# A two-layer hybrid decoder step: joins spread one block per chunk, a residual fetch moved behind two weight pairs, norm sums moved among the logits, search rounds moved

## The diff under test

The eight blocks of the two joins beside a channel mixer are taken one per chunk: the update in chunk `at[n]`, the scaling and low part one chunk later (`GU_LAG`), the addition of the squares one more later; the unrolled part of the gate-and-up product grows from 5 pairs to 8 (half 0) and 7 (half 1), and the narrow sums and spreads on TensorE move with it. The store of the residual in the first of these mixers moves to after the seventh pair. In the output product of layer 1 of half 0, the fetch of the residual comes after weight pairs 1 and 2 instead of before pair 1. The sums of one norm (`hidden_post(0, 1)`) move from before the attention of half 1 to after its second block of logits. One round of the search moves from the second down product to the first.

```diff
--- before.py
+++ after.py
@@ -443,7 +443,8 @@
         GAIN_POST = ((G_MIX_POST, 0), (G_FFN_POST, 0), (G_MIX_POST, 1), (G_FFN_POST, 1))
         GAIN_PRE = ((G_FFN_PRE, 0), (G_MIX_PRE, 1), (G_FFN_PRE, 1))
         OUT_AT = ((0, 1), (2,), (3,), (4,), (5,), (6,), (7,), (), ())
-        GU_AT = {1: (0, 1), 2: (2,), 3: (3, 4), 4: (5,), 5: (6, 7)}
+        GU_AT = ((1, 2, 3, 5, 6, 7, 9, 10), (1, 2, 3, 4, 5, 6, 7, 8))
+        GU_LAG, SQ_LAG, GU_PAIRS = 1, 3, (8, 7)
         V_AT = {0: (), 1: (0,), 2: (1, 2), 3: (3,), 4: (4, 5), 5: (6,), 6: (7,)}
         ROWS_OF = 5
 
@@ -785,12 +786,14 @@
                 if g:
                     sp.wait_ge(S("z_rows"), 2)
                     sp.dma_start(outs["new_sgu_v_sample"][0].rearrange("b t d -> (b t) d"), ZO[:]).then_inc(S("st_out"), 16)
-                else:
-                    sp.wait_ge(S("a_lo"), 8 * a_at_(0, "gate") + 8)
-                    sp.wait_ge(S("x0_out"), 32)
-                    for q in range(2):
-                        sp.dma_start(XT[q][:], x0_dram[:, 4 * q:4 * q + 4, :]).then_inc(S("first_in"), 16)
-                rest(phase("oo", g))
+                    rest(phase("oo", g))
+                    return
+                some(phase("oo", g), 1, 3)
+                sp.wait_ge(S("a_lo"), 8 * a_at_(0, "gate") + 8)
+                sp.wait_ge(S("x0_out"), 32)
+                for q in range(2):
+                    sp.dma_start(XT[q][:], x0_dram[:, 4 * q:4 * q + 4, :]).then_inc(S("first_in"), 16)
+                rest(phase("oo", g), 3)
 
             def store_rows(g):
                 for k, _, w in tiles(g):
@@ -820,9 +823,9 @@
             gated(0)
             ph = phase("gu", 1, 0, 0)
             head(ph)
-            some(ph, 1, 4)
+            some(ph, 1, 7)
             store_resid(2)
-            rest(ph, 4)
+            rest(ph, 7)
             head(phase("dn", 1, 0, 0))
             rest(phase("dn", 1, 0, 0))
             channel(1, 0, (1,))
@@ -985,7 +988,7 @@
                 x_hi, x_lo = (a_hi, a_lo) if ph.g or ph.layer == 0 else (b_hi, b_lo)
                 first = 0
                 if between:
-                    first = 5
+                    first = GU_PAIRS[ph.g]
                     pe.wait_ge(S("a_lo"), 8 * a_at_(ph.g, 2 * ph.layer) + 8)
                     for local in range(2 * first):
                         def ready(k):
@@ -1294,6 +1297,8 @@
                         if t < 2:
                             mm = pe.matmul(PS[:, 2 * x, P * t:P * t + P], IDB[:], MCB[:], start=False, stop=True)
                         mm.then_inc(S("qk_mm"), 1)
+                        if g and t == 4 and z == 1:
+                            hidden_post(0, 1)
                     elif kind == "tr":
                         if kk == 0:
                             pe.wait_ge(S("p_norm"), 8 * t + 4 * z + 4)
@@ -1544,7 +1549,6 @@
             down(phase("dn", 0, 0, 0))
             gate_up(phase("gu", 0, 0, 1))
             down(phase("dn", 0, 0, 1))
-            hidden_post(0, 1)
             attend(1)
             attend_sample()
             pe.wait_ge(S("exps"), 8)
@@ -1562,18 +1566,18 @@
                 (2, 0): lambda: hidden_pre(1, 0),
                 (3, 4): lambda: hidden_root(1, 0)})
             gate_up(phase("gu", 1, 0, 0), {
-                (0, 6): lambda: hidden_post(0, 2),
-                (1, 3): lambda: hidden_spread(0, 2),
-                (8, 0): lambda: hidden_pre(0, 2),
-                (9, 0): lambda: hidden_root(0, 2)})
+                (0, 4): lambda: hidden_post(0, 2),
+                (1, 2): lambda: hidden_spread(0, 2),
+                (GU_AT[1][7] + SQ_LAG, 4): lambda: hidden_pre(0, 2),
+                (GU_AT[1][7] + SQ_LAG + 1, 6): lambda: hidden_root(0, 2)})
             down(phase("dn", 1, 0, 0))
             gate_up(phase("gu", 1, 0, 1))
             down(phase("dn", 1, 0, 1))
             gate_up(phase("gu", 0, 1, 0), {
-                (0, 7): lambda: hidden_post(1, 1),
-                (1, 4): lambda: hidden_spread(1, 1),
-                (8, 0): lambda: hidden_pre(1, 1),
-                (9, 0): lambda: hidden_root(1, 1)})
+                (0, 4): lambda: hidden_post(1, 1),
+                (1, 2): lambda: hidden_spread(1, 1),
+                (GU_AT[0][7] + SQ_LAG, 4): lambda: hidden_pre(1, 1),
+                (GU_AT[0][7] + SQ_LAG + 1, 6): lambda: hidden_root(1, 1)})
             down(phase("dn", 0, 1, 0))
             gate_up(phase("gu", 0, 1, 1))
             down(phase("dn", 0, 1, 1))
@@ -1976,7 +1980,7 @@
                         wait(act, S("free_d1"), ph.base["d", 1] + i + 1)
                         act.activation(flat(HR[:, 0, ds(i, 1), 0:T[g]]), TT[:, 1, 0:T[g]], ACT.Copy).then_inc(S("h_hi"), 1)
                 warm(ACT.Silu)
-                loop(ph, take, early, 5 if aside else 0, aside)
+                loop(ph, take, early, GU_PAIRS[g] if aside else 0, aside)
 
             def down(ph, mp):
                 g = ph.g
@@ -2169,17 +2173,20 @@
 
             def channel_aside(g, s):
 
+                at = GU_AT[1 - g]
+
                 def aside(c):
                     if c is None:
                         if (g, s) == (0, 2):
                             act.wait_ge(S("x0_out"), 64)
+                        return
+                    for n in range(NB):
+                        if at[n] + GU_LAG == c:
+                            hidden_block(g, s, n)
+                    if c == at[7] + SQ_LAG:
+                        root(r_at("pre", g, s), g)
                         warm(ACT.Silu)
-                        return
-                    for n in GU_AT.get(c, ()):
-                        hidden_block(g, s, n)
-                    if c == 7:
-                        root(r_at("pre", g, s), g)
-                    if c == 9:
+                    if c == at[7] + SQ_LAG + 1:
                         keep_root(g, s)
                 return aside
 
@@ -2267,7 +2274,7 @@
                         pool.tensor_tensor(flat(HR[:, 1, ds(i, 1), 0:T[g]]), TT[:, 1, 0:T[g]],
                                            flat(HR[:, 0, ds(i, 1), 0:T[g]].bitcast(F32)), ALU.subtract).then_inc(S("h_lo"), 1)
 
-                first = 5 if aside else 1
+                first = GU_PAIRS[g] if aside else 1
                 for i in range(first):
                     turn(i, ph, i + 1)
                 with pool.Fori(first, ph.iters - 1) as i:
@@ -2296,9 +2303,12 @@
 
             def channel_aside(g, s):
 
+                at = GU_AT[1 - g]
+
                 def aside(c):
-                    for n in GU_AT.get(c, ()):
-                        resid_lo(g, s, n, z_home(g, s, n))
+                    for n in range(NB):
+                        if at[n] + GU_LAG == c:
+                            resid_lo(g, s, n, z_home(g, s, n))
                 return aside
 
             def in_stage(g):
@@ -2783,8 +2793,6 @@
                 else:
                     dve.wait_ge(S("w_used"), phase("dn", 0, 0, 1).c0 + 8)
                     mask(4)
-                    dve.wait_ge(S("n_sum"), r_at("post", 0, 1) + 1)
-                    dve.tensor_copy(NSUM[:], PS[:, 7, 0:8].rearrange("p (k a) -> p k a", a=2)[:, :, 0]).then_inc(S("ns_cp"), 1)
                 pending, step = [], 0
                 LAG = 2
                 for kind, t, z, kk in items(g):
@@ -2807,6 +2815,9 @@
                         dve.tensor_scalar(MX[:, 1, c], MX[:, 0, c], -(HD ** -0.5), None, ALU.mult).then_inc(S("nm"), 1)
                         if z == 4 and t % 4 < 3:
                             mask(t + 1)
+                        if hh == 33:
+                            dve.wait_ge(S("n_sum"), r_at("post", 0, 1) + 1)
+                            dve.tensor_copy(NSUM[:], PS[:, 7, 0:8].rearrange("p (k a) -> p k a", a=2)[:, :, 0]).then_inc(S("ns_cp"), 1)
                         pending.append((hh, step))
                         if hh == 1:
                             keys_lo(1)
@@ -2947,7 +2958,7 @@
                     if aside and isinstance(i, int):
                         aside(2 * i + 1)
 
-                start = 5 if aside else 0
+                start = GU_PAIRS[g] if aside else 0
                 for i in range(start):
                     body(i)
                 if aside:
@@ -3197,17 +3208,20 @@
 
             def channel_aside(g, s):
 
+                at = GU_AT[1 - g]
+
                 def aside(c):
-                    if c == 8:
-                        inverse(r_at("pre", g, s), g)
                     if c is None:
                         if (g, s) == (0, 2):
                             dve.wait_ge(S("x0_out"), 64)
                         return
-                    for n in GU_AT.get(c, ()):
-                        hidden_update(g, s, n)
-                    for n in GU_AT.get(c - 1, ()):
-                        hidden_square(g, s, n)
+                    for n in range(NB):
+                        if at[n] == c:
+                            hidden_update(g, s, n)
+                        if at[n] + SQ_LAG - 1 == c:
```

(9 more changed lines are left out.)

## The program it belongs to

```python
D_MODEL, SEQ, D_FF, TOPK_MAX = 1024, 1024, 2816, 256

def _swiglu(h, w_gu, w_down):                       # the channel mixer
    gate, up = jnp.split(h @ w_gu, 2, axis=-1)
    return (jax.nn.silu(gate) * up) @ w_down

for layer in range(2):
    ap, as_ = _rmsnorm(hp, norm_mix_pre[layer]), _rmsnorm(hs, norm_mix_pre[layer])
    # layer 0: indexer scores, top 256 keys per query, softmax attention over them; beside it a pooling mixer
    # layer 1: gelu(h @ w_in) split into u, v; layernorm(v) mixed over 128 positions; (u * s) @ w_out
    mp, ms = mixer(ap), mixer(as_)
    hp = hp + _rmsnorm(mp, norm_mix_post[layer])
    hs = hs + _rmsnorm(ms, norm_mix_post[layer])
    hp = hp + _rmsnorm(_swiglu(_rmsnorm(hp, norm_ffn_pre[layer]), w_ffn_gate_up[layer], w_ffn_down[layer]), norm_ffn_post[layer])
    hs = hs + _rmsnorm(_swiglu(_rmsnorm(hs, norm_ffn_pre[layer]), w_ffn_gate_up[layer], w_ffn_down[layer]), norm_ffn_post[layer])
```

## Baseline

| | |
|---|---|
| median of three runs | 2720.67 us (2716.0 to 2721.64) |
| profiled execution, its own time | 2715.65 us |
| span of its profile | 2713.8 us |
| TensorE busy | 2551.1 us (94%) |
| VectorE busy | 1316.2 us (48%) |
| ScalarE busy | 1032.1 us (38%) |
| GpSimd busy | 1252.1 us (46%) |
| chain that ended last, by engine | TensorE 74%, VectorE 6%, GpSimd 3%, ScalarE 3%, DMA 1% |

### One profiled run, no edit

How to read it: one execution, slowest core, us unless ns; L and a number is a source line. 1 busy time by engine, 2 the same in 40 slices (tenths; PEclk the granted TensorE clock), 3 DMA queues, 4 the chain that set the end, 5 groups by cost and what they waited for, 6 DMA issues and landing times.

```text
span 2713.8 us, 42487 instructions
## 1 busy us (share of the span) xinstructions
PE 2551.1 (94%) x15117; PEld 2274.0 (84%) x15121; DVE 1316.2 (48%) x1775; ACT 1032.1 (38%) x1536; POOL 1252.1 (46%) x634
## 2 busy tenths in 40 slices
PE   6989859999997899989899999899999999999999
PEld 5779547788885769879899999688889999999999
DVE  4466787788877756545320334530334253220234
ACT  4545754432233655634322222432333435222222
POOL 4444343664664524535443443654553334443442
PEclk9989979999998999999899999999999999999999
DMA  6435011333333141432332232233343321222232
GB/s 163 114 103 145 22 59 55 101 101 92 99 105 110 35 150 55 130 96 78 101 92 71 83 92 73 70 102 88 97 133 92 109 74 48 85 85 78 81 91 71
DMA packets 451032, 246.37 MB, mean 91 GB/s; under 512 B 86668, under 2 KB 439648, under 8 KB 449383
## 3 DMA queue, kind: packets, MB, share of 16 engines
q1 hardware_dynamic: 450927, 244.99, 31.0%
HBM read 221.23 MB, written 23.82 MB: 90 GB/s over the span
## 4 chain that ended last, share of the span: by engine, by line
PE 74%; DVE 6%; POOL 3%; ACT 3%; issue 2%; DMA 1%; SPq 0%; DVEq 0%; POOLq 0%; ACTq 0%
PE psum L875 64%; POOL w_lo L2231 1%; PE psum L1210 1%; DVE probs_t L2818 1%; PE psum L1302 1%; DVE row_stats L2805 1%; PE psum L1292 1%; POOL act_split L2287 1%; PE psum L1312 1%; PE psum L915 1%; PE psum L1040 1%; ACT w_hi L1601 1%; PE psum L1420 1%; ACT probs_t L1916 0%; PE psum L1066 0%
## 5 line engine op out<-in xcount | busy, mean ns | idle before, releaser
L2231 POOL TENSOR_TENSOR w_lo<-w_raw,w_hi 128x1024 fp32r<-128x1024 f32 (+1 forms) x334 | 857.1, 2567 | 1167.8 <-ACT w_hi L1601 1167.4
L875 PE MATMUL psum<-act_split,w_hi 128*128 128x288 f32 (+1 forms) x5200 | 1053.4, 317 | 6.0 <-POOL w_lo L2231 6.0
L1601 ACT ACTIVATE w_hi<-w_raw 128x1024 fp32r<-128x1024 f32 (+1 forms) x334 | 374.8, 1123 | 1317.9 <-PE psum L875 1268.3
L875 PEld LDWEIGHTS psum<-act_split,w_hi 128*128 128x128 f32 x5200 | 810.8, 190 | 51.3 <-POOL w_lo L2231 6.2
L875 PE MATMUL psum<-act_split,w_lo 128*128 128x288 f32 (+1 forms) x2600 | 647.6, 315 | 0.0
L875 PE MATMUL psum<-hidden_split,w_hi 128*128 128x288 f32 (+1 forms) x2112 | 462.9, 328 | 7.6 <-DVE mixed L2974 6.9
L875 PEld LDWEIGHTS psum<-act_split,w_lo 128*128 128x128 f32 x2600 | 435.4, 190 | 20.1
L875 PEld LDWEIGHTS psum<-hidden_split,w_hi 128*128 128x128 f32 x2112 | 340.2, 189 | 35.9 <-DVE mixed L2974 7.3
L875 PE MATMUL psum<-act_split_first,w_hi 128*128 128x512 f32 x1088 | 343.7, 397 | 5.8 <-POOL w_lo L2231 5.6
L875 PE MATMUL psum<-hidden_split,w_lo 128*128 128x288 f32 (+1 forms) x1056 | 288.3, 327 | 0.0
L875 PEld LDWEIGHTS psum<-act_split_first,w_hi 128*128 128x128 f32 x1088 | 205.4, 191 | 50.9 <-POOL w_lo L2231 7.7
(11 more groups left out here) (337 smaller groups left out, 2445.6 us busy)
## 6 DMA issues: line engine op xcount, KB each, us to landing
w_raw<-in_w_ffn_gate_up SPq DMA_DIRECT2D x352, 256.0 KB, 3.1
w_raw<-in_w_ffn_down SPq DMA_DIRECT2D x64, 384.0 KB, 3.6
w_raw<-in_w_ffn_down SPq DMA_DIRECT2D x64, 320.0 KB, 4.0
w_raw<-in_w_in_odd SPq DMA_DIRECT2D x64, 256.0 KB, 3.0
w_raw<-in_w_in_even SPq DMA_DIRECT2D x60, 256.0 KB, 3.8
w_raw<-in_w_out_odd SPq DMA_DIRECT2D x32, 256.0 KB, 3.1
x_rows<-in_x_prompt SPq DMA_DIRECT2D x8, 512.0 KB, 6.1
w_raw<-in_w_out_even SPq DMA_DIRECT2D x32, 128.0 KB, 2.8
```

The source lines that it names most:

```text
L875: mm = pe.matmul(PS[:, 2 * p + b, 0:hi - lo], w[:, p, at], x(k)[:, lo:hi], start=(k == order[0] and w is WH and x is x_hi), stop=(k == ord ...
L1601: act.activation(WH[:, p, 0:n], WR[:, p, 0:n], ACT.Copy).then_inc(S("w_hi"), 1)
L2231: pool.tensor_tensor(WL[:, p, 0:n], WR[:, p, 0:n], WH[:, p, 0:n].bitcast(F32), ALU.subtract).then_inc(S("w_lo"), 1)
```

## Expected

TensorE was taken as the limit, standing still at the four places changed. Joins 21, residual fetch 7 and rounds 6.5, minus 1 for narrow sums, gave 33.5 us less, about 2687 us, 2674 to 2706 with 8 chances in 10.

## On the chip

Change in run time: -1.6%.

The changed kernel takes 2675.65 us (median of four runs, 2674.95 to 2678.85) against 2718.73 us before (2716.0 to 2721.64): 43.1 us less, a ratio of 0.9844 with a 95% interval of 0.9827 to 0.9861. The span of its profiled execution is 2673.1 us, 40.7 us shorter than the span before.

The account below looks back on a forecast made before the run.

Parts of the forecast that it names:

- Joins: Beside the sample-side and prompt-side mixers: 15.1 and 12.6 us lost against the undisturbed rate; three quarters come back, 21 us.
- The busy share: In the join stretches VectorE, ScalarE and GpSimd are busy 60% or less, so their work fits at one block per chunk.
- Fetch of the residual: Output product: a weight pair queued behind the residual holds the chain 7.77 us; asked for earlier it has landed; 7 us less.
- Search round: TensorE waits 6.9 us for two VectorE rounds; one fewer removes nearly all, the longer first down stage has room; 6.5 us less.
- Narrow sums among the logits: Attention starts when GpSimd's queries end, whatever TensorE summed before; behind the second logits the sums stand in the chain; 1 us lost.
- The way to a slower kernel: Joins: GpSimd's 1.82 us operand split delays a weight split in 25 chunks; 45 us replace 27.7, time 2726 us; slower 0.04.

## Afterwards

### Why the prediction was right in direction and short in size

The change was forecast to bring 33.5 us, to 2687 us in a range of 2674 to 2706; it brought 43.1, to 2675.65. Matmul by matmul the two traces give: the two joins (the norms and residual addition of one half beside the channel mixer of the other) 12.8 and 12.5 us less, the output product with the fetch of the residual 10.0 less, the down product with the search rounds 9.0 less, and the attention of half 1 1.2 more. That is the cause of the measured outcome: TensorE bounds the kernel, and its stops at four places, with the slow clock behind them, are gone or nearly so. That these add up to 43.1 us to the tenth is luck, as code that was not changed took 3.0 us longer in the same two traces.

- **Joins, forecast 21 us, measured 25.3.** The forecast took the loss beside the joins, 27.7 us by the undisturbed rate, and counted three quarters, since VectorE, ScalarE and GpSimd were said to be busy for 60% of these stretches or less and would fit once the blocks are spread. In the prompt-side join that share is misread: VectorE was busy for 39.58 of its 58 us (68%) and GpSimd for 37.72 (65%). The spreading still gained 12.5 us there, where nothing but the stagger, its longer unrolled part and its sums changed. For the sample-side join the step failed in its cause. With the store of the residual moved by one weight pair alone, and the blocks clustered as before, that stretch gained 9.9 of the 12.8 us: SyncE had waited for the last block with the store and issued no weights for 18.5 us, and the ninth chunk's then landed 7.70 us after their issue against a median of 3.1. With the blocks spread but the store two pairs earlier than in the changed kernel, the stretch gained 0.1 us. The forecast put TensorE's stop there down to the engines and had no term for the move of the store, so that its number for the joins came near is in part luck.
- **The busy share was not enough of a reason.** With one block per chunk but its scaling and low part in the same chunk as its update, the prompt-side join kept only 4.2 of the 12.5 us, and TensorE waited five times for a weight's low part, while GpSimd was busy for 42 of 65 us. Of the other 8.3 us, 1.6 go with a lower clock at the narrow sums (granted 0.83 over 10 us) and 6.7 with the missing lag of one chunk; that the lag works by taking the wait for the update out of GpSimd's order is read from those waits.
- **Sums of the joins, not in the forecast.** The narrow sums that open each join come two or three products earlier than before and wait 1.1 and 1.6 us for VectorE's last squares. With them put back, the two joins took 2.9 and 1.9 us less, in one execution of 2667.71 us. The change gave 4.8 us away here.
- **Fetch of the residual, forecast 7 us, measured 10.0.** The forecast priced it by the weight transfer of 7.77 us behind the residual, less a little for a later pair. TensorE itself stood for 6.6 us, as it still had matmuls when the transfer began; that stop went, and no later pair was held up. Here, too, SyncE had waited with the fetch and issued no weights from 1179.4 to 1196.2 us. The term was too small by the clock: the granted clock was 0.50 for the 10 us around the restart, and that cost 3.4 us more.
- **Search round, forecast 6.5 us, measured 9.0.** The same term is missing: TensorE stood 6.9 us for two rounds of VectorE's search, then came a stretch at a granted clock of 0.50 that cost 2.1. The added round in the first down product cost nothing, since TensorE runs from 500.9 to 849.3 us without a break.
- **Narrow sums among the logits, forecast 1 us lost.** The attention of half 1 lost 1.2 us, which looks right, and the sums do stand in the chain, for 1.50 us. But with the round and the fetch changed and the sums left where they were it lost 2.1. So the forecast's reason is not shown. The loss is not a longer wait for GpSimd's queries either: from the end of the down product to the first logits both kernels take 8.6 us. It goes with the moved round and with the clock: over the 50 us from the end of the down product the granted clock was 0.86 before, 0.80 in the changed kernel and 0.80 with the sums left in place. What lowers it stays open.
- **The way to a slower kernel** was GpSimd's operand split ahead of a weight's low part in each of 25 chunks, 45 us. There are only 16 such chunks, as each join has eight blocks and takes one per chunk. The wait did not come: the changed kernel waits 5.2 us for low parts over its whole span. Without the lag it begins to show, 5.2 us in one join alone.

The Trainium skill, page "TensorE: Matmul & The Clock Gate", section "Terms", estimates the penalty of throttled time as that time multiplied by the share of the clock withheld. For the 10 us at 0.50 around the restart of the output product that estimate is 5 us; measured were 3.4 us beyond the stop. TensorE was busy for only 6.78 of these 10 us, and half of that is 3.4.

### What to carry to other kernels

Where one engine bounds a kernel, price a stop of it as its length plus the slower clock behind it; here stops of 6.9 and 6.6 us cost 2.1 and 3.4 us more, and one of 1.1 us cost 1.8 more. Before a stop is put down to busy engines, look in the chain for a transfer that waits for a result and has the next weights behind it on the same issuing engine. When work is spread over in-order engines, let each stage run one step behind the one that feeds it: without that lag a third of the gain was left in one join here, and all of it in the other.

### What the runs showed of the hardware

A wait of 1.1 us, with eight one-column sums of 1.02 us behind it, went with a granted clock of 0.83 over 10 us and cost 2.9 us. Three kernels have that wait, and all three show the fall. The trace before had the same matmuls without that wait and at full clock, as did the kernel with the sums put back (81 matmuls in that window against 58).

The same wait need not cost the clock each time. In the prompt-side join a wait of 1.6 us at the same sums left the granted clock at 1.00 over 90 us in the changed kernel. In the kernel without the lag the same wait of 1.6 us went with 0.83 over 10 us. In a trace, then, a short wait has to be priced from the granted clock beside it and not from its length.
